# Weighting gathered expert rows on ScalarE and summing them by float32 transposes

**Trace summary.** One profiled execution on the slowest core, in us unless ns is written; L12 is line 12 of the kernel. 1 busy time (PEld: TensorE's weight loads), 2 busy tenths in 40 slices (PEclk: granted clock), 3 DMA queues, 4 the chain that ended last, 5 costly groups with the idle time before them and its releaser, 6 DMA issues. The chain is left out here.

```text
span 3901.4 us, 30992 instructions
## 1 busy us (share of the span) xinstructions
PE 3105.9 (80%) x7708; PEld 1301.6 (33%) x7708; DVE 2228.6 (57%) x4968; ACT 1036.2 (27%) x3089; POOL 1309.2 (34%) x1104
## 2 busy tenths in 40 slices
PE   6996789777777777777699999897777777777776
PEld 1443354222322322322224444542223223223222
DVE  1105452666676767766753342526666667677667
ACT  0114312323233333333200000122333333333333
POOL 0002101455454455445300000014544544544553
PEclk8997899999999999999999999999999999999999
DMA  8111033999999999999872210339999999999998
GB/s 306 67 70 42 11 129 137 421 422 422 421 422 422 404 422 422 409 422 422 361 249 71 74 43 33 130 130 422 422 422 421 422 422 411 422 422 412 422 421 336
DMA packets 214486, 1196.07 MB, mean 307 GB/s; under 512 B 19215, under 2 KB 36367, under 8 KB 83272
## 3 DMA queue, kind: packets, MB, share of 16 engines
q0 software_dynamic: 147456, 1073.81, 66.3%
q1 hardware_dynamic: 66952, 121.31, 9.2%
HBM read 1192.95 MB, written 2.10 MB: 306 GB/s over the span
## 5 line engine op out<-in xcount | busy, mean ns | idle before, releaser
L1153 PE MATMUL psum<-weight_ring,cols 128*128 128x512 f32 x2048 | 963.5, 614 | 305.5 <-ACT cols L1101 305.5
L1013 DVE CUSTOM_DVE_ANT_0 weight_ring<-weight_ring,xm_rows 128x1024 f32<-128x1024 f32 x512 | 627.6, 1228 | 515.8 <-DMA weight_ring<-in_peer_uv,current 377.1
L973 POOL DMA_INDIRECT weight_ring<-in_peer_uv,current x480 | 589.7, 1228 | 603.3 <-PE psum L1153 527.7
L1153 PEld LDWEIGHTS psum<-weight_ring,cols 128*128 128x128 f32 x2048 | 375.8, 193 | 893.6 <-ACT cols L1101 510.3
L1153 PE MATMUL psum<-rows_ring,cols 128*128 128x512 f32 x1024 | 478.0, 610 | 162.7 <-ACT cols L1101 162.7
L1153 PE MATMUL psum<-mod_rows,cols 128*128 128x512 f32 x1024 | 472.8, 604 | 153.5 <-ACT cols L1101 153.5
L1093 ACT ACTIVATE dots<-dots 128x2 f32<-128x2 f32 x512 | 104.1, 203 | 1666.2 <-DVE dots L1013 1666.2
L1013 DVE CUSTOM_DVE_ANT_0 mod_rows<-mod_rows,xm_rows 128x1024 f32<-128x1024 f32 x256 | 313.2, 1225 | 166.3 <-DMA mod_rows<-in_peer_uv,current 140.7
L1013 DVE CUSTOM_DVE_ANT_0 rows_ring<-rows_ring,xm_rows 128x1024 f32<-128x1024 f32 x256 | 310.9, 1224 | 159.8 <-DMA rows_ring<-in_peer_uv,current 138.4
L973 POOL DMA_INDIRECT mod_rows<-in_peer_uv,current x240 | 302.6, 1261 | 292.9 <-PE psum L1153 254.5
L973 POOL DMA_INDIRECT rows_ring<-in_peer_uv,current x240 | 283.6, 1182 | 301.5 <-PE psum L1153 261.8
(11 more groups left out here) (212 smaller groups left out, 2639.3 us busy)
## 6 DMA issues: line engine op xcount, KB each, us to landing
weight_ring<-in_mod_w SPq DMA_DIRECT2D x24, 2048.0 KB, 9.1
weight_ring<-in_peer_wq SPq DMA_DIRECT2D x16, 1024.0 KB, 5.6
weight_ring<-in_hy_w_in SPq DMA_DIRECT2D x6, 2048.0 KB, 8.1
weight_ring<-in_ab_w_in SPq DMA_DIRECT2D x5, 2048.0 KB, 7.8
weight_ring<-in_peer_uv,current POOLq DMA_INDIRECT x480, 12.2
weight_ring<-in_ab_w_out SPq DMA_DIRECT2D x2, 2048.0 KB, 8.2
weight_ring<-in_hy_w_out SPq DMA_DIRECT2D x2, 2048.0 KB, 8.3
mod_rows<-in_peer_uv,current POOLq DMA_INDIRECT x240, 12.1
```

Source lines behind the costliest of these rows:

```text
L973: pool.indirect_dma_start(out=ring[slot], out_offset=None, in_=table, in_offset=bass.IndirectOffsetOnAxis(ap=index, axis=0)).then_inc(m.ro ...
L1013: dve.tensor_tensor_reduce(out=u, in0=u, in1=m.xm[:, t, :], scale=1.0, scalar=0.0, op0=ALU.mult, op1=ALU.add, accum_out=dots[:, n % RING:n ...
L1153: mm = pe.matmul(m.psum[:, 2 * t + half, :], diagonal[:, slot, :], v_part[slot][:, half * HALF:(half + 1) * HALF], start=False, stop=False)
```

**Timings so far.**

| what | value |
|---|---|
| time of the profiled execution, and its span | 3903.19 us, 3901.4 us |
| TensorE busy, matmul | 3105.9 us (80%) |
| VectorE, ScalarE, GpSimd busy | 2228.6 (57%), 1036.2 (27%), 1309.2 us (34%) |
| indirect gathers | 1073.81 MB, 66.3% of the 16 DMA engines' span |
| gather issue to landing, median | 12.2 us |
| VectorE dot, 128x1024 | 1.225 us, x1024 |
| ScalarE diagonal, 128x128 from SBUF | 0.393 us alone, 0.69 us for two |
| ScalarE activation in the mixer, 128x768 from SBUF | 0.933 us |
| ScalarE copy from PSUM, 128x512 | 0.587 us |
| ScalarE table load | 1.283 us |

**Reference program.**

```python
def peer(h, wq, keys, u_tab, v_tab):
    ...
    gate = jax.nn.softmax(top_s, axis=-1)
    def block(args):                       # 128 tokens
        xb, ib, gb = args
        act = jax.nn.gelu(jnp.einsum('nd,nhkd->nhk', xb, u_tab[ib]).astype(F32), approximate=False)
        w = (gb * act).astype(xb.dtype)
        return jnp.einsum('nhk,nhkd->nd', w, v_tab[ib])
```

**Patch.** ScalarE multiplies each v row in place by its weight instead of writing a diagonal. TensorE adds each weighted slot to PSUM by eight 128x128 float32 transposes, so that the sum of a tile stands transposed; at the end of a tile ScalarE copies it to SBUF (`take_turned`) and TensorE turns it back with eight more transposes. The three semaphores are new.

```diff
-        diagonal = columns[:, 2 * D:3 * D].rearrange("p (j k) -> p j k", j=RING)
+        turned = columns[:, 2 * D:3 * D]
...
                     for j in range(2):
-                        last = act.activation(diagonal[:, at + j, :], m.ident[:], ACT.Copy, scale=weights[:, at + j:at + j + 1])
-                    last.then_inc(m.diagonals_ready, 1)
+                        v = v_part[at + j]
+                        act.activation(v, v, ACT.Copy, scale=weights[:, at + j:at + j + 1]).then_inc(m.rows_scaled, 1)
+
+            def take_turned(t):
+
+                act.wait_ge(m.sums_ready, layer * TT + t + 1)
+                if t >= 1:
+                    act.wait_ge(m.experts_ready, layer * TT + t)
+                act.copy(turned, m.psum[:, 2 * t:2 * t + 2, :].rearrange("p b n -> p (b n)")).then_inc(m.sums_taken, 1)
...
                     section_weights(t * sections + q, True)
+                take_turned(t)
                 if t >= 1:
                     norm_tile_scalar(m, act, moments)
...
-                        pe.wait_ge(m.diagonals_ready, pairs_before + (t * sections + q) * pairs + pair + 1)
                         for j in range(2):
                             slot = (2 * pair + j) % RING
-                            for half in range(2):
-                                mm = pe.matmul(m.psum[:, 2 * t + half, :], diagonal[:, slot, :],
-                                               v_part[slot][:, half * HALF:(half + 1) * HALF], start=False, stop=False)
+                            pe.wait_ge(m.rows_scaled, slots_before + (t * sections + q) * 32 + 2 * pair + j + 1)
+                            for k in range(KT):
+                                mm = pe.matmul(m.psum[:, 2 * t + k // 4, (k % 4) * P:(k % 4 + 1) * P], v_part[slot][:, k * P:(k + 1) * P],
+                                               m.ident[:], is_transpose=True, start=False, stop=False)
                             mm.then_inc(m.v_used, 1)
                 for half in range(2):
                     mm = pe.matmul(m.psum[:, 2 * t + half, :], zeros[:, 0:P], zeros[:], start=False, stop=True)
+                mm.then_inc(m.sums_ready, 1)
+
+                pe.wait_ge(m.sums_taken, layer * TT + t + 1)
+                for k in range(KT):
+                    mm = pe.transpose(m.psum[:, 2 * t + k // 4, (k % 4) * P:(k % 4 + 1) * P], turned[:, k * P:(k + 1) * P], m.ident[:])
                 mm.then_inc(m.experts_ready, 1)
```

More of the change, by code:

```diff
@@ L1600, in program @@
         m.gates_copied = sem("gates_copied")
+        m.rows_scaled = sem("rows_scaled")
+        m.sums_ready = sem("sums_ready")
+        m.sums_taken = sem("sums_taken")
         m.diagonals_ready = sem("diagonals_ready")
```

**Estimate beforehand.** The row gathers were taken to set the pace, with the loss at tile ends: 9 us at four middle ends, 9 at two layer ends, 1 at first boundaries. Sum +19 us, giving 3924 us, range 3906 to 3945.

**Outcome.** The kernel now needs 0.91% more time.

The changed kernel takes 3939.48 us (median of 4 runs, 3933.86 to 3942.96) against 3903.72 us (median of 4, 3899.28 to 3906.66) for the kernel before: a ratio of 1.0091, 95% interval 1.0074 to 1.0109, so 35.8 us slower.

A forecast was written before the change was run, and what follows sets the result against it.

The forecast's parts named there:

- the term for the tile ends in the middle of a layer: At four tile ends inside the layers, the next slots come free 2 to 2.5 us later: 9 us slower in all.
- the one for the layer ends: At the end of each layer the delay is fully exposed: 4 to 5 us, twice, 9 us slower.
- Steady stretches: Between tile ends row gathers set the pace, 5 us a pair; TensorE and ScalarE stay under it: no change.
- The late root: At a tile's end the norm's square root starts about 9.0 us after the last dot, not 4.3: VectorE 4.7 us late.
- a slow clock adds a few: TensorE's slow clock adds a few us on top of the +19 us sum; no exact size was given.
- the first tiles: At the first tile boundaries of the layers: 1 us slower in all.
- The strongest contrary case: Behind four tile ends, short transposes close the starved 3.7 us: 3899 us; chances 0.09 faster, 0.16 within 0.2%.

**Why the prediction was right, and where its sum was too small.**

The direction and the place were right; the term for the tile ends in the middle of a layer was too small, and the one for the layer ends a little. The kernel became 35.8 us slower (3903.72 to 3939.48 us), inside the forecast range of 3906 to 3945 us, but the likeliest case had been 19 to 20 us slower, 3924 us.

**The main cause.** At the end of a token tile ScalarE now copies the transposed sums, and this copy waits for TensorE. In ScalarE's order the square root of the previous tile's norm stands behind it. VectorE waited 38.1 us in all for these roots, against 2.2 us before, 6.0 us more on average at each of six tile ends; its next dots, the slots they release and the gathers follow. With only the order turned round, the root ahead of the copy, the wait fell to 2.4 us and the kernel took 3915.19 us, 1.0022 times the kernel before instead of 1.0091. With the copy and the second transposes left out altogether, so that the sums stay transposed, it took 0.9988 times, and with these alone added to the old products 1.0098 times. The Trainium skill, "TensorE: Matmul & The Clock Gate", section "Architectural detail: the array is 16× 32×32, not 1× 128×128", says of the engines' queues that ScalarE's is strictly first in, first out; the trace agrees: behind tile 1 of layer 0 VectorE's part of the root was done at 1294.26 us, and it started only at 1299.91 us, 0.02 us after the table load behind the copy (1298.61 + 1.28 us).

**Steady stretches.** The prediction held that between the tile ends nothing would change, since the gathers set the pace and TensorE and ScalarE stay under the 5 us in which a pair of rows comes. That was right: the transfers still fill their engines there (share 1.01, 421 GB/s), with ScalarE busy 2.87 us of 5 and TensorE 3.42. A ScalarE pass over a 128x1024 row took 1.142 us, where 1.17 had been estimated (the line through the prediction's two figures, 0.393 us for 128 and 0.933 us for 768 columns, gives 1.15). The Trainium skill, "ScalarE: Activation LUTs", section "What ACT_TABLE_LOAD costs", gives 186 ns + 0.833 ns a column and 93 ns for a pointer operand, by which the pass is an estimated 1.13 us; the trace agrees.

**The late root.** Forecast: 4.7 us late. Measured, with the start of the norm as zero: 4.1 us where TensorE's last 16 transposes (2.14 us) and closing products (1.98 us) run at the full clock, 5.6 us where the transposes are slow (3.60 us), 7.5 us where the closing products are slow too (3.78 us); 6.0 us on average. Of each delay 1.28 us is the table load, which in the kernel before ran while ScalarE waited for the variance anyway (1288.82 to 1290.10 us, the root at 1291.58). The forecast's "a slow clock adds a few" was this, and it belonged into the term.

**The middle tile ends: the step that failed.** The prediction let only 2 to 2.5 us of the delay reach the gathers, because scaling plus transposes would be that much shorter than the products at the low clock that they replace; four such ends, 9 us. Behind the end of tile 1 of layer 0 the first freed slot was gathered into 20.7 us after the last dot, against 16.5 us before: 4.2 us later; at the other three ends it was 2.8, 4.5 and 5.9 us. The shorter chain gave back 1.4 us (from the end of the second dot to the gather 4.7 us instead of 6.1), no more, since ScalarE's pass comes ahead of the transposes and these run at the low clock too. So both parts of the term missed: the roots behind it came 5.7 us late on average at these ends instead of 4.7, and 1.4 us were given back instead of 2.2 to 2.7. The four tiles with a norm at their head (tiles 2 and 3 of each layer) took 1302.6 and 1299.4 us in two profiles, against 1286.4 and 1284.9: 13 to 18 us in place of 9.

**The layer ends.** Forecast: 9 us for both. Measured, from a layer's last dot to the end of its last norm, both layers added: 45.4 and 45.1 us against 33.2, so 12 us. At the end of layer 0 the root was 7.5 us late, with closing products of 3.78 us.

**The rest.** One us was forecast for the first tiles (0 and 1 of each layer); two profiles give 2.2 us less and 3.7 us more than the mean of before. TensorE's clock goes with this: where the copy of tile 0's sums came 6.1 us after the last dot, at three of the four ends of tile 0 in these profiles, tile 1 took 319.5 to 320.2 us, as before; where the closing products took 3.78 us instead of 1.98 and the copy came after 9.4 us, it took 324.4 us, and in the kernel with only the order turned round, where both copies came that late, 324.2 and 324.8 us. Outside the tiles and the layer ends some 4 to 10 us of the 34 to 36 timed remain. Code that the change does not touch took 1166.5 and 1173.7 us in two profiles of the kernel before, and 1175.4 and 1174.6 us in two of the changed one, so this can be scatter; whether a part belongs to the change stays open.

**The way to the other side.** The strongest contrary case, short transposes closing the starved gap behind a tile's end, is real but small: without the copy and the second transposes the four tiles with a norm at their head take 1282.2 us, 3.4 us less than before. It could not pay for the late root.

**What to carry to other kernels.**

When a change gives an in-order engine a job that waits for another engine, look at what stands behind that job in its order; a short operation on which a third engine waits goes first. A stage that is bound by transfers hides dearer steps only as long as its buffers are kept turning: its weak places are the joints at which another chain stops the release of buffers, and a change is priced there. Price such a joint at both levels of the clock.

**What the runs showed of the hardware.**

TensorE's granted clock averaged 0.99 over the first two tiles with the products (busy 459.70 of 610 us) and 0.74 with the transposes (371.27 of 615 us); with products of zeros added to the transposes it was 0.98. In the steady part of the changed kernel it swung between the two levels from pair to pair, as TensorE's timeline shows:

```profile
1368.32 2.13 PE L1161 MATMUL psum<-ident_sb,mod_rows 128*128 128x128 f32 x16 [1.58 <-ACT mod_rows L1102]
...
1378.25 3.67 PE L1161 MATMUL psum<-ident_sb,weight_ring 128*128 128x128 f32 x16 [1.87 <-ACT weight_ring L1102]
```

Sixteen transposes took 2.13 us at 2.4 GHz and 3.67 us at 1.2 GHz. The Trainium skill, "TensorE: Matmul & The Clock Gate", section "Part 4: PE-mode transpose", says that the full clock does not engage for transposes; here it did: another 16 took 2.13 us at 1287.06 us, at a granted clock of 1.00 and after some 300 us with nothing but transposes on the engine, and the measurement decides.

The level at which the closing products happen to fall differs between executions of one kernel: in one profile of the changed kernel the root after tile 2 of layer 1 came 11.81 us after the norm's start, with closing products of 3.78 us, in the other 8.48 us, with 1.98 us.
